# Hymba-style layer: transposes of the retention stage moved from TensorE to DMA, masks to ScalarE

**Profile.** How to read it: one execution, slowest core, us unless ns; L and a number is a source line. 1 busy time by engine, 2 the same in 40 slices (tenths; PEclk the granted TensorE clock), 3 DMA queues, 4 the chain that set the end, 5 groups by cost and what they waited for, 6 DMA issues and landing times.

```text
span 812.6 us, 14018 instructions; the slowest of 8 cores (809.3 to 812.6 us)
## 1 busy us (share of the span) xinstructions
PE 783.9 (96%) x4948; PEld 422.2 (52%) x4948; DVE 352.3 (43%) x575; ACT 311.5 (38%) x630; POOL 197.0 (24%) x240
## 2 busy tenths in 40 slices
PE   3999999899999999999999999999999999999996
PEld 2786454455555454555555555555555544444444
DVE  4687667787787686422222222222222213322222
ACT  3487222455555566424344343434434111111111
POOL 5015116877865645200000101000000000000000
PEclk9999999999999999999999999999999999999999
DMA  8885957245656443155253342513120023233311
GB/s 176 164 253 127 190 88 134 72 148 143 166 136 136 123 127 79 53 166 101 52 93 64 68 88 53 104 27 53 27 42 11 3 79 105 113 121 105 121 59 65
DMA packets 38612, 81.95 MB, mean 101 GB/s; under 512 B 17088, under 2 KB 18880, under 8 KB 37776
## 3 DMA queue, kind: packets, MB, share of 16 engines
q1 hardware_dynamic: 29920, 53.12, 21.4%
q0 software_dynamic: 8400, 27.79, 20.3%
q10 hardware_dynamic: 224, 0.15, 0.1%
HBM read 85.70 MB, written 19.60 MB: 130 GB/s over the span
## 4 chain that ended last, share of the span: by engine, by line
PE 85%; issue 3%; DMA 3%; DVE 3%; ACT 2%; POOL 2%; DVEq 0%; SPq 0%; POOLq 0%; ACTq 0%
PE pb L1009 19%; PE pb L1013 19%; PE pb L1054 19%; PE pb L763 11%; PE pb L754 6%; PE pb L875 6%; DMA sb_X<-xp 2%; DMA sb_wd<-cwb 1%; POOL sb_gst L650 1%; PE pb L746 1%; ACT sb_gu L1146 1%; PE pb L1065 1%; PE pb L865 1%; DVE sb_ht L1347 1%; DVE sb_ht L1350 1%
## 5 line engine op out<-in xcount | busy, mean ns | idle before, releaser
L1009 PE MATMUL pb<-sb_xt,sb_gu 128*128 128x422 bf16 (+1 forms) x880 | 175.5, 342 | 1.4 <-DVE sb_wd L1415 1.4
L1013 PE MATMUL pb<-sb_xt,sb_gu 128*128 128x422 bf16 (+1 forms) x880 | 175.5, 342 | 0.0
L1486 DVE TENSOR_TENSOR sb_ht<-pb,sb_sgate 128x422 bf16<-128x422 f32 (+1 forms) x110 | 65.9, 599 | 248.5 <-PE pb L1013 243.9
L1054 PE MATMUL pb<-sb_wd,sb_ht 128*128 128x512 bf16 x704 | 152.1, 379 | 0.0
L1209 ACT ACTIVATE sb_sgate<-pb 128x422 f32<-128x422 f32 (+1 forms) x110 | 57.5, 523 | 181.9 <-PE pb L1009 181.9
L1009 PEld LDWEIGHTS pb<-sb_xt,sb_gu 128*128 128x128 bf16 x880 | 85.3, 97 | 73.0 <-issue 1.6
L1013 PEld LDWEIGHTS pb<-sb_xt,sb_gu 128*128 128x128 bf16 x880 | 85.4, 97 | 72.2
L763 PE MATMUL pb<-sb_ht,sb_xt 128*128 128x512 bf16 (+1 forms) x528 | 121.7, 383 | 0.7 <-DVE sb_X L1408 0.4
L1054 PEld LDWEIGHTS pb<-sb_wd,sb_ht 128*128 128x128 bf16 x704 | 68.9, 98 | 83.0
L754 PE MATMUL pb<-sb_xt,sb_wd 128*128 128x512 bf16 (+3 forms) x672 | 90.7, 294 | 2.3 <-DVE sb_xt L1261 2.3
L763 PEld LDWEIGHTS pb<-sb_ht,sb_xt 128*128 128x128 bf16 (+1 forms) x528 | 50.3, 99 | 56.4 <-issue 3.4
(11 more groups left out here) (133 smaller groups left out, 710.0 us busy)
## 6 DMA issues: line engine op xcount, KB each, us to landing
sb_X<-xp SPq DMA_DIRECT2D x32, 512.0 KB, 4.7
yp<-sb_X SPq DMA_DIRECT2D x32, 512.0 KB, 2.7
sb_gu<-gub POOLq DMA_DIRECT2D x22, 512.0 KB, 6.2
sb_X<-yp SPq DMA_DIRECT2D x16, 512.0 KB, 3.9
sb_wd<-wdb POOLq DMA_DIRECT2D x11, 512.0 KB, 8.2
sb_ht<-wretb POOLq DMA_DIRECT2D x4, 1024.0 KB, 23.7
sb_wd<-cwb POOLq DMA_DIRECT2D x12, 256.0 KB, 9.1
sb_wd<-srT SPq DMA_DIRECT2D x8, 256.0 KB, 3.0
```

What stands on the lines that cost most here:

```text
L1009: ins = e.matmul(PB[bg][:, :c1 - c0], lhsT=GU[:, f % 3, kc, 0:128], rhs=XT[:, kc, c0:c1], start=(kc == 0), stop=(kc == 7))
L1013: ins = e.matmul(PB[bu][:, :c1 - c0], lhsT=GU[:, f % 3, kc, 128:256], rhs=XT[:, kc, c0:c1], start=(kc == 0), stop=(kc == 7))
L1054: ins = e.matmul(PB[bk][:n, :], lhsT=HT[:, f, mcol(t):mcol(t) + n], rhs=WD[:, f, cb * 512:(cb + 1) * 512], start=(f == 0), stop=(f == NFF ...
L1486: e.tensor_tensor(out=HT[:, f, c0:c1], in0=PB[gu_banks(k)[1]][:, :c1 - c0], in1=sgate[:, k % 2, :c1 - c0], op=ALU.mult).then_inc(S["dve_ht ...
```

**Timings so far.**

| what | us |
|---|---|
| time, median of 3 runs (lowest, highest) | 814.26 (814.15, 814.7) |
| the profiled execution, its time | 814.5 |
| its span on the slowest core (all cores) | 812.6 (809.3 to 812.6) |
| PE busy | 783.9 (96%) |
| DVE busy | 352.3 (43%) |
| ACT busy | 311.5 (38%) |
| POOL busy | 197.0 (24%) |
| 232 to 248 us: PE, DVE, ACT, POOL busy of 16 | 16.00, 10.90, 8.55, 11.51 |
| ACT pass over 128 x 1024 columns (L1138), mean in 150:340 | 1.15 |
| ACT: start of the centred squares in step 3 (L1155) | 142.94 |
| DMA share in 184:200, 232:248, 296:312 | 0.49, 0.76, 0.37 |

**Task.**

```python
z = rmsnorm(x) @ w_in                        # b, c, h (convolution) and q, k, v, g (retention)
conv_out = b * causal_conv3(c * h)
q, k = rope(q), rope(k) * 64 ** -0.5         # 8 heads of 64
# per chunk of 128 tokens, state S (64 x 64 a head):
o = ((q @ k.T) * decay) @ v + (q * q_decay) @ S
S = decay_L * S + (k * k_decay).T @ v
ret_out = silu(g) * groupnorm(o) * ret_norm_g
x = x + concat(conv_out, ret_out) @ w_out
x = x + (silu(rmsnorm(x) @ w_gate) * (rmsnorm(x) @ w_up)) @ w_down
y = rmsnorm(x)
```

**Modification.** From the fourth step on, queries and keys are summed by GpSimd side by side into one tile of 1024 columns and transposed by one DMA, with two buffers; TensorE projects queries and keys one step ahead (tile i+1 in step i). The normed rows of every tile are transposed by a DMA straight into the mixing columns. The scale by the retention norm's weights, which ScalarE applied while it copied those columns, now goes onto the output weights, once, at step 2. The masked keys are made by ScalarE instead of GpSimd. In the diff below the lists of semaphores and some waits are left out.

```diff
@@ -141,6 +141,19 @@
 N2_DMA = NORD - 4
 
 
+QK_DMA = 4
+
+
+def qk_buf(i):
+
+    return 1 if i >= QK_DMA and i % 2 == 0 else 0
+
+
+def qk_turns(i, b):
+
+    return sum(1 for j in range(QK_DMA, i + 1) if qk_buf(j) == b)
+
+
 def turns(j, r):
 
     j = min(j, N2_DMA)
...
@@ -299,9 +312,12 @@
 
     t1 = R3.f32(2 * 512).rearrange("p (r n) -> p r n", r=2)
     t2 = R3.f32(2 * 512).rearrange("p (r n) -> p r n", r=2)
-    vS = R3.bf(512); qrot = R3.bf(512); ktil = R3.bf(512); vbf = R3.bf(512)
-    QK = R3.bf(1024).rearrange("p (r h n) -> p r h n", r=2, h=4)
-    QT, KT = QK[:, 0], QK[:, 1]
+    vS = R3.bf(512)
+    rows_a = R3.bf(1024)
+    vbf = R3.bf(512)
+    QK = (R3.bf(1024).rearrange("p (r h n) -> p r h n", r=2, h=4),
+          S0B[:, 2:4, :].rearrange("p c n -> p (c n)").rearrange("p (r h n) -> p r h n", r=2, h=4))
+    qk_rows = (rows_a, S0B[:, 0:2, :].rearrange("p c n -> p (c n)"))
     PT = R3.bf(1024).rearrange("p (r h n) -> p r h n", r=2, h=4)
     cen = R3.f32(512)
     assert R3.at <= 3 * 8 * 384, R3.at
...
@@ -394,6 +410,34 @@
             else:
                 w.wait_ge("d_x%d" % (L % 4), 16 * ((L - 1) // 4 + 1))
 
+        def queries_of(i):
+            return qk_rows[qk_buf(i)][:, 0:512]
+
+        def keys_of(i):
+            return kS if i in (0, SIDX) else qk_rows[qk_buf(i)][:, 512:1024]
+
+        def qk_landed(w, i):
+
+            if qk_turns(i, qk_buf(i)):
+                w.wait_ge("d_qk%d" % qk_buf(i), 16 * qk_turns(i, qk_buf(i)))
+
+        def qk_ready(w, i):
+
+            if i < QK_DMA:
+                w.wait_ge("act_QK", i)
+            else:
+                qk_landed(w, i)
+
+        def qk_free(w, i):
+
+            if i == QK_DMA:
+                w.wait_ge("pe_pv", SIDX)
+            elif i == QK_DMA + 1:
+                w.wait_ge("pe_qtr", i - 2)
+                w.wait_ge("pe_ktr", i - 2)
+            elif i > QK_DMA:
+                qk_landed(w, i - 2)
+
         def x1_stored(w, j):
 
             w.wait_ge("o_x%d" % ((L_RES + j - 1) % 4), 16 * ((j - 1) // 4 + 1))
...
@@ -412,6 +456,12 @@
             columns2_landed(w, j)
             if j > N2_DMA:
                 w.wait_ge("dve_xt2", j - N2_DMA)
+
+        def mixed_landed(w, j):
+
+            for r in range(2):
+                if (j + r) // 2:
+                    w.wait_ge("d_mx%d" % r, 16 * ((j + r) // 2))
 
         def y_stored(w, j):
 
...
@@ -446,6 +496,25 @@
                     w.wait_ge("d_t2%d" % (j % 3), 16 * (turns(j, j % 3) - 1))
                 e.dma_start_transpose(out=XT[:, :, mcol(t):mcol(t) + n], in_=xs_row(j)[:n, 0:D]).then_inc(
                     S["d_t2%d" % (j % 3)], 16)
+
+            def queries_keys(i):
+
+                n = rows(ORDER[i])
+                w.wait_ge("pool_q", i)
+                w.wait_ge("pool_k", updates(i))
+                w.wait_ge("pe_pv", i - 2 if i > QK_DMA else SIDX)
+                qk_free(w, i)
+                e.dma_start_transpose(out=QK[qk_buf(i)][:, :, :, :].rearrange("p r h n -> p (r h) n")[:, :, :n],
+                                      in_=qk_rows[qk_buf(i)][:n, :]).then_inc(S["d_qk%d" % qk_buf(i)], 16)
+
+            def mixed_rows(j):
+
+                t = ORDER[j]
+                n = rows(t)
+                w.wait_ge("dve_ro", j)
+                mixed_landed(w, j - 1)
+                e.dma_start_transpose(out=MIXT[:, 4:8, mcol(t):mcol(t) + n], in_=ro[:n, :]).then_inc(
+                    S["d_mx%d" % (j % 2)], 16)
 
             e.dma_start(out=Xm[:NMETA, 0:D], in_=meta).then_inc(S["d_xm"], 16)
             for t in range(1, 18):
...
@@ -477,6 +546,8 @@
             load_s0(0)
             load_s0(1)
             for i in range(3, NORD + 3):
+                if i - 2 <= NORD - 1:
+                    mixed_rows(i - 2)
                 if i >= 4:
                     store_x1(i - 3)
                     if i - 3 <= N2_DMA:
...
@@ -485,6 +556,8 @@
                     x1_stored(w, i - 3)
                     w.wait_ge("act_xs2", i - 3)
                     load_x(L_RES + i, x_rows(ORDER[i + 1]), rows(ORDER[i + 1]))
+                if i + 1 < NORD:
+                    queries_keys(i + 1)
                 c = i - SIDX - 2
                 if 0 <= c < 8:
                     store_so(c)
...
@@ -553,15 +626,22 @@
             def q_sum(i):
                 n = rows(ORDER[i])
                 w.wait_ge("dve_rq", i)
-                w.wait_ge("pe_qtr", i - 1)
-                e.tensor_tensor(out=qrot[:n, :], in0=t1[:n, 0, :], in1=t2[:n, 0, :], op=ALU.add).then_inc(S["pool_q"], 1)
+                if i < QK_DMA:
+                    w.wait_ge("pe_qtr", i - 1)
+                else:
+                    qk_free(w, i)
+                e.tensor_tensor(out=queries_of(i)[:n, :], in0=t1[:n, 0, :], in1=t2[:n, 0, :], op=ALU.add).then_inc(S["pool_q"], 1)
 
             def k_sum(i):
                 n = kv_rows(i)
                 w.wait_ge("dve_rk", updates(i))
-                w.wait_ge("pe_ktr", i - 1)
-                w.wait_ge("pe_kv", updates(i - 1) if i else 0)
-                e.tensor_tensor(out=(kS if i == 0 else ktil)[:n, :], in0=t1[:n, 1, :], in1=t2[:n, 1, :],
+                if i < QK_DMA:
+                    w.wait_ge("pe_ktr", i - 1)
+                    w.wait_ge("pe_kv", updates(i - 1) if i else 0)
+                else:
+                    qk_free(w, i)
+                    w.wait_ge("pe_kv", updates(i - 2))
+                e.tensor_tensor(out=keys_of(i)[:n, :], in0=t1[:n, 1, :], in1=t2[:n, 1, :],
                                 op=ALU.add).then_inc(S["pool_k"], 1)
 
             def load_cw(cc, br, name):
...
@@ -658,14 +738,6 @@
                 e.tensor_tensor(out=sg[:n, j % 2, :], in0=sg[:n, j % 2, :], in1=cen[:n, :],
                                 op=ALU.mult).then_inc(S["pool_cg"], 1)
 
-            def key_mask(c):
-                w.wait_ge("pe_skv", c - 1)
-                w.wait_ge("pool_k", 1)
-                e.tensor_tensor(out=km[:64, c % 2, :, :, :],
-                                in0=kS[:64, :].rearrange("p (h e) -> p h e", h=8).unsqueeze(2).to_broadcast([64, 8, 2, 64]),
-                                in1=seqmask[:64, c, :].unsqueeze(1).unsqueeze(3).to_broadcast([64, 8, 2, 64]),
-                                op=ALU.mult).then_inc(S["pool_km"], 1)
-
             def sample_decay(c):
                 w.wait_ge("dve_s0t", c + 1)
                 s3 = S0r[:, c % 2, :].rearrange("p (h e) -> p h e", h=8)
...
@@ -674,7 +746,6 @@
 
             q_sum(1)
             state_decay(0)
-            key_mask(0)
             q_sum(2)
             k_sum(2)
             gate_centred(1)
...
@@ -682,20 +753,22 @@
             q_sum(3)
             k_sum(3)
             for i in range(2, NORD):
-                if i > 3:
-                    q_sum(i)
+                if 3 < i < NORD - 1:
+                    q_sum(i + 1)
                 if i >= 4:
                     rsqrt2(i - 3)
-                if i > 3:
-                    k_sum(i)
+                if 3 < i < NORD - 1:
+                    k_sum(i + 1)
                 if i > 2:
                     gate_centred(i - 1)
                     gn_rsqrt(i - 1)
+                    if i == 3:
+                        k_sum(4)
                     state_decay(i - 1)
+                    if i == 3:
+                        q_sum(4)
                 if 0 <= i - SIDX - 2 < 8:
                     sample_decay(i - SIDX - 2)
-                if 0 <= i - SIDX < 8:
-                    key_mask(i - SIDX)
                 if i in (10, 12, 14):
 
                     w.wait_ge("pe_pv", SIDX)
...
@@ -709,7 +782,7 @@
             rsqrt2(last - 1)
             rsqrt2(last)
 
-            w.wait_ge("pe_rotr", last)
+            mixed_landed(w, last)
             w.wait_ge("o_nrs0", 16 * 4)
             w.wait_ge("o_nrs1", 16 * 4)
             w.wait_ge("o_nrp", 16)
...
@@ -821,15 +894,15 @@
                                            rhs=s0[:, h * 64:(h + 1) * 64], start=False,
                                            stop=(c == 7 and h == 7), skip_group_check=True)
                 else:
-                    w.wait_ge("act_QK", i)
+                    qk_ready(w, i)
                     w.wait_ge("act_Sbf", updates(i - 1))
                     for hp in range(4):
-                        ins = e.matmul(PB[7][:n, hp * 128:(hp + 1) * 128], lhsT=QT[:, hp, :n], rhs=Sbf[:, hp, :],
+                        ins = e.matmul(PB[7][:n, hp * 128:(hp + 1) * 128], lhsT=QK[qk_buf(i)][:, 0, hp, :n], rhs=Sbf[:, hp, :],
                                        start=False, stop=(hp == 3), skip_group_check=True)
                 ins.then_inc(S["pe_pv"], 1)
 
             def state_products(i):
-                (kk, vv) = (kS[64:80, :], vS[64:80, :]) if i == 0 else (ktil, vbf)
+                (kk, vv) = (kS[64:80, :], vS[64:80, :]) if i == 0 else (keys_of(i), vbf)
                 w.wait_ge("pool_k", updates(i))
                 w.wait_ge("dve_v", updates(i))
                 w.wait_ge("dve_pt", 2 * i)
...
```

(200 more changed lines are left out.)

**Forecast.** TensorE was taken to bind by a hair, 12.15 us a step beside a loop of 12.1. Shorter steps (2.5 us less), last step (3 less) and start (1.5 more) gave 4 us less: 810.3 us, range 806.5 to 816.

**After the run.** Slower: a run takes 1.0% more time than it did.

The changed kernel takes 823.07 us (median of four executions) against 814.23 us before: ratio 1.010, 95% interval 1.0085 to 1.0114. The medians given in this document are over all executions, while the ratios leave out those in a slower state, here one of 933.34 us; the other three took 821.14, 821.86 and 824.27. It is slower by about 8 us, where 4 us less was forecast. The profiled execution took 821.86 us; its slowest core is core 6.

What follows compares the result with a forecast made beforehand.

Steps and rivals of the forecast that it cites:

- the loop: Each step, key projection through VectorE and GpSimd to the next query projection: steps fall from about 12.3 to 12.1 us, 2.5 us over 12.
- the start: ScalarE's four passes over the output weights, about 1.1 us each, and a longer prologue before step four: 1.5 us more.
- the last step: End of the stage: no projections for queries and keys, and its loop loses the key rotation: 3 us less.
- the saved 0.67 us a step: TensorE work that leaves each step with the transposes, at most some 10 us over the stage.
- The cost of a transpose: On TensorE: eight query and key transposes occupy 0.45 us, four row transposes half that, not 219 ns each.
- The rival of the prediction: DMA transposes land late and hold up each output projection: 0.7 us a step over 14 steps, 820 us; slower 0.21.
- the landing of rows and of queries and keys: DMA transposes of rows and of queries land 3.1 us after issue.
- slack for the rows in sample steps: Normed rows, with a state store first in the queue, keep 1 to 2 us before the output projection needs them.

**Why the prediction was wrong: right on the loop, wrong on the start and on the last step.**

**The main cause.** The changed kernel is slower than the one before by a ratio of 1.0100, some 8 us of 814, and the larger half of that comes from four passes of ScalarE that scale the output weights, put at the end of step 2. There they first wait 4.06 us for the weights to land and then run for 4.26 us, and the copy of queries and keys that the next scores need stands behind them. TensorE waits 3.9 to 4.7 us for it, by core, and then runs for a while at the lower of its two clocks (granted 0.50 of 2.4 GHz, that is 1.2), for some 3 us on five cores and for 10 us or more on three. Without the passes the ratio to the kernel before falls from 1.0100 to 1.0042, 4.7 us of 814; with the passes kept and only moved behind that copy, where they no longer wait for the weights, it is 1.0046. So it is the place and not the work.

**The step that failed first: the start.** The prediction said that the passes and the longer prologue would cost 1.5 us. They cost 7.4 us up to the end of step 4 (medians of the cores: from the first transposes of queries to there 35.3 us before, 42.7 after). It had the passes right at about 1.1 us each, but took them for a short delay: it left out that ScalarE, which works in order, also waits for the weights' DMA, 4.06 us, which in the kernel before was first needed at the samples' output projection, later; and it left out the clock. The same passes alone, in the kernel before with its old order, cost 0.2% (815.72 us). From the first transposes to the first gate product of the FFN they cost 2.7 us there (197.0 to 199.7) and 4.4 in the new order (199.3 without them, 203.7 with). In the new order the masks and the projections of step 4 follow on them. That this is why they cost more there is argued; how much of the difference is the masks' and how much the order's was not separated.

**The second: work moved ahead is not given back in full at the end.** With the passes gone, the end of step 4 is still later than before: 39.1 us against 35.3 after the first transposes by the medians, and on the cores that kept the full clock 38.35 against 35.25, 3.1 us. By then TensorE has projected queries and keys of one more step, 16 matmuls of 216 ns, 3.5 us, and its waits in the stretch sum to about the same (4.2 us on such a core, 3.8 before). That this work is what the 3.1 us are is worked out from the timelines; the one run that put the samples' output projection back in its earlier place brought new waits (a ratio of 1.0073 where it had been 1.0042) and does not decide it. The prediction took 3 us back in the last step, which has no such projections and whose loop loses the key rotation. But there VectorE's masked scores come late. Timeline of TensorE in the changed kernel, values of step 16 and the first gate product, and the first gate product in the kernel before:

```profile
319.10 0.39 PE L885 MATMUL pb<-sb_wd 128*128 128x64 bf16 x8 [1.76 <-DVE sb_wd L1490]
...
329.99 2.97 PE L1078 MATMUL pb<-sb_xt,sb_gu 128*128 128x422 bf16 x8 [2.70 <-DVE sb_wd L1490]
```

```profile
323.96 1.59 PE L1009 MATMUL pb<-sb_xt,sb_gu 128*128 128x422 bf16 x8 [1.41 <-DVE sb_wd L1415]
```

TensorE waits 1.76 and 2.70 us for VectorE's masked scores, 4.46 us in all, where the kernel before waited 1.41 us at the gate. From the start of step 17 to the gate was 13.8 us before and is about 12.2 now (a step of 12.1 after 305.69 begins at 317.8): 1.6 us came back, not 3. On seven of the eight cores the clock also falls after that wait (the first eight gate matmuls take 1.83 to 2.97 us instead of 1.59), and their FFN stretch takes 490.0 to 490.2 us. On the eighth, core 1, the wait is the same, the clock stays full, and the stretch takes 488.4 us, as long as before (488.6):

```profile
326.39 1.59 PE L1078 MATMUL pb<-sb_xt,sb_gu 128*128 128x422 bf16 x8 [2.70 <-DVE sb_wd L1490]
```

So the 1.4 us that the FFN stretch is longer are the clock's. The prediction had nothing for them.

**What was right: the loop.** The prediction said that the saved 0.67 us a step cannot show, since key projection, rotation, centring, inverse root, normed rows, residual and next query projection form a loop of 12.1 us. Steps came out at 12.10 to 12.11 us, against a mean of 12.33 before: twelve of them would give 2.7 us, where 2.5 were forecast, had no rows been late. With the first residual moved ahead of the normed rows, which takes GpSimd's inverse root and the normed rows out of that loop, steps fell to 11.53 us and the ratio to the kernel before from 1.0100 to 1.0023, 6.3 us. With the row transposes put back on TensorE, steps stayed at 12.10. The cost of a transpose was right too: 56 ns from start to start, not the 219 ns of its record. The Trainium skill, "TensorE: Matmul & The Clock Gate", section "Wait — 56ns, not 53.3ns?", gives 55.6 ns for 128 columns and 215.7 ns for 512 at the full clock; the trace agrees (0.22 us for four, 1.73 us for eight of 512).

**The rival of the prediction: late row transposes.** The prediction named as a risk that late DMA transposes hold up every output projection, 0.7 us a step, for a time of 820 us. The time came out near that, but by another cause; the agreement is luck. Late rows occur, but in few steps. The prediction took 3.1 us for the landing of rows and of queries and keys alike, from another, like transpose, and left 1 to 2 us of slack for the rows in sample steps. Rows land after 2.8 us in the median and nearly all arrive in time. Queries and keys land after 5.1 us, later than assumed, and on no core does TensorE's timeline show a wait for them. One row transpose is late. In the profiled execution the same output projection, that of step 11, waits on every core, 1.1 to 2.9 us. GpSimd issues its first load of the gate and up weights right ahead of that row transpose, which then takes the longest of all 17 to land, 9.7 us after its issue (view of the row transposes' line; GpSimd's timeline; SyncE's timeline; TensorE's timeline):

```profile
DMA to landing us min/median/max: 2.4/2.8/9.7
```

```profile
241.56 0.64 POOL L616 DMA_DIRECT2D sb_gu<-gub  x1
```

```profile
242.18 1.22 SPq L516 DMA_TRANSPOSE sb_ht<-sb_wd  x1
```

```profile
251.99 3.26 PE L949 MATMUL pb<-sb_ht 128*128 128x512 bf16 x8 [2.79 <-DMA sb_ht<-sb_wd]
```

With the row transposes on TensorE the thirteen steps took 158.4 us on every core instead of up to 161.5, but the start and the FFN stretch became longer by 0.6 and 0.7 us, and the kernel as a whole was only 0.05% faster (ratio 1.0095 against 1.0100, intervals that overlap). So late rows are a side cost. That the load is what delays the transpose is read from their order in time; no run took the load away.

**Sum.** From the first transposes to the first gate product the kernel before takes 197.0 us and the changed one 203.7: 6.7 us more, of which 4.4 go with the passes where they stand. The other 2.3 are worked out and not separated by runs: the longer start without the passes, 3.8 by the medians (3.1 of work moved ahead and the rest clock), less 2.7 of shorter steps and 1.6 of a shorter last step, plus what late rows cost (TensorE's waits for them in steps 5 to 17 sum to 1.5 to 4.0 us, by core). With 1.4 us of FFN it is 8.1 us, as the ratio of 1.0100 says.

**What to carry to other kernels.**

A pass that may run anywhere must not stand in front of a step that others wait for, least of all if it has a DMA to wait for: price it with its wait and with what its in-order engine holds back, not only with its own length. Work taken off the busiest engine gains only down to the next loop through the other engines; follow that loop from one buffer release to the next before counting a saving (here 12.15 us of TensorE work beside a loop of 12.1). And work moved a step ahead is paid for in the prologue at once, while the last step gives it back in full only if that engine sets the end there.

**What the runs showed that was not expected.**

An idle TensorE can cost more than the idle time: after 4.27 us of waiting the next eight matmuls of 512 columns took 3.60 us instead of 1.89, and after 2.70 us ahead of the FFN eight gate matmuls took 2.97 instead of 1.59, with granted clocks of 0.50 (148 to 152 us) and 0.71 (331 to 335 us). It is not the same on every core: after the same 2.70 us one core of eight kept the full clock and took 1.59.

A transpose that is ready can be held by its queue. With the order of step 4 changed, the transpose of rows ready at 146.3 was issued at 160.15, since SyncE's program put ahead of it a transpose that waited for its own data until 155.9, and then a store and a load of state. The Trainium skill, "DMA: Bandwidth & Descriptors", section "Anatomy of one DMA — SWDGE (gpsimd) path", says that DMA engines do not wait on semaphores and the wait happens on the issuing sequencer. The trace agrees: SyncE issued nothing between the row transpose of 139.38 and 156.00.
